# A hybrid attention and mixture-of-experts trunk on one core: unread products moved, norm weights spread by TensorE, up words of 25 experts on ScalarE's queue

## The edit

The row of the first norm's weights comes as 4 KB and is spread over the partitions by two products with a row of ones, into PSUM, where VectorE reads it; before, a DMA wrote it to all 128 partitions (512 KB). Five unread products at the start become two, eight ahead of layer 1 become four, one in the router goes, two after the masks become one, and three are put in front of the last expert's up products. The up weights of experts 4 to 16 and 20 to 31 (25 of 32, in each layer) are issued by ScalarE on its own queue, right after it sees that the gate and up products of expert e - 3 are done; those of gate and down stay on SyncE's.

```diff
+UP_ON_ACT = [e for e in range(PLACES + 1, E) if not LISTED <= e < LISTED + PLACES]
...
+        gain_row = view("gain_row", gain_mix, 0, (D,), rows=1)
+        ones_row = view("ones_row", hT, D, (P,), rows=1)
...
+            sp.dma_start(gain_row, A["norm_mix"][0:1, :]).then_inc(gain_mix_in, 16)
             for t in range(TT):
                 sp.dma_start(x[:, t, :], A["x"].rearrange("b (t p) d -> p (b t) d", p=P)[:, t, :]).then_inc(x_in[t], 16)
-                if t == 0:
-                    sp.dma_start(gain_mix[:, :], A["norm_mix"][0:1, :].broadcast_to((P, D))).then_inc(gain_mix_in, 16)
             sp.dma_start(tab[:, :], A["tables"]).then_inc(tab_in, 16)
...
                     expert(l, e, 0)
-                    expert(l, e, 1)
+                    if e not in UP_ON_ACT:
+                        expert(l, e, 1)
                     sp.wait_ge(down_done, l * E + before + 1)
...
                     sp.wait_ge(gu_done, l * E + e - PLACES + 1)
-                    for i in range(2):
-                        expert(l, e, i)
+                    expert(l, e, 0)
                     sp.wait_ge(down_done, l * E + e - PLACES + 1)
...
+            pool.memset(ones_row, 1.0).then_inc(ones_row_ready, 1)
             pool.memset(eps_c[:, :], EPS).then_inc(eps_ready, 1)
...
+            pe.wait_ge(ones_row_ready, 1)
+            pe.wait_ge(gain_mix_in, 16)
+            for half in range(2):
+                pe.matmul(psS[:, half, :], ones_row, gain_row[:, half * 512:half * 512 + 512], start=True, stop=True).then_inc(gain_psum, 1)
             pe.wait_ge(x_in[0], 16)
-            keep_warm(psO[:, 0, :], 5, x[:, 0, 0:P], x[:, 0, 0:S])
+            keep_warm(psO[:, 0, :], 2, x[:, 0, 0:P], x[:, 0, 0:S])
...
                 if l:
-                    keep_warm(psA[:, 0, :], 8)
+                    keep_warm(psA[:, 0, :], 4)
...
                 router(0)
-                keep_warm(psO[:, 0, :], 1)
                 transposes(l, 1, 1)
...
                 pe.matmul(psO[0:1, 1, S:S + E], ones[:, 0:1], mask[:, 1, :], start=False, stop=True).then_inc(rank_psum, 1)
-                keep_warm(psO[:, 0, :], 2)
+                keep_warm(psO[:, 0, :], 1)
...
                     if e == E - 1:
                         combine_three()
+                        keep_warm(psA[:, 1, :], 3)
                     pe.wait_ge(arrives[0], loaded)
                     pe.wait_ge(arrives[1], loaded)
...
+                def next_up(e):
+
+                    if place_of(e) == LATE:
+                        act.dma_start(late_home(1), weights_of(l * E + e, 1)).then_inc(late_in[1], 16)
+                    else:
+                        slot = 3 * place_of(e) + 1
+                        act.dma_start(kn(slot), weights_of(l * E + e, 1)).then_inc(slot_in[slot], 16)
+
...
                     act.wait_ge(gu_done, n + 1)
+                    if e + PLACES in UP_ON_ACT and e != TWICE:
+                        next_up(e + PLACES)
                     act.activation(sg[:, :], psT[:, e % 2, 0:P], ACT.Silu).then_inc(sg_ready, 1)
...
                         act.wait_ge(twice_pe, l * 3 + 2)
+                        next_up(TWICE + PLACES)
...
-                dve.wait_ge(gain_mix_in, l * 16 + 16)
+                if l:
+                    dve.wait_ge(gain_mix_in, l * 16 + 16)
+                else:
+                    dve.wait_ge(gain_psum, 2)
...
-                        dve.scalar_tensor_tensor(h[:, t, c], row, rs[:, t:t + 1], gain_mix[:, c], ALU.mult,
-                                                 ALU.mult).then_inc(h_ready, 1)
+                        gain = gain_mix[:, c] if l else psS[:, half, :]
+                        dve.scalar_tensor_tensor(h[:, t, c], row, rs[:, t:t + 1], gain, ALU.mult, ALU.mult).then_inc(h_ready, 1)
```

More of the change, by code:

```diff
@@ L371, in build @@
         gain_free = sem("gain_free")
+        gain_psum = sem("gain_psum")
+        ones_row_ready = sem("ones_row_ready")
         bias_row = sem("bias_row")
@@ L514, in gate_tile, with weights_of, late_home @@
             return u, kn(u % RING)[:, :, g % 4 * P:(g % 4 + 1) * P], ring_r[u % RING][:, :, g % 4 * P:(g % 4 + 1) * P]
+        def weights_of(index, i):
+            name = ("w_exp_gate", "w_exp_up", "w_exp_down")[i]
+            return A[name].rearrange("l e a b -> (l e) a b")[ds(index, 1), :, :].rearrange("o (p k) n -> p (o k) n", p=P)
+        def late_home(i):
+            return late_down if i == 2 else late_gu[:, i, :, :]
         BIAS_SRC, CONSTS = 3, 3
```

## What the kernel has to compute

```python
def rms_norm(x, g):
    y = xf * lax.rsqrt(jnp.mean(xf * xf, axis=-1, keepdims=True) + RMS_EPS)
    return y * g

for l in range(DEPTH):                                   # DEPTH = 2
    h = rms_norm(x, norm_mix[l])
    proj = h @ w_in[l]                                   # 1024 x 4352
    dq, dk, dv, wq, wk, wv, gates = jnp.split(proj, IN_SPLITS, axis=-1)
    o_diff = diff_attention(...)                         # 4 heads, dense
    o_win = window_attention(...)                        # 8 query heads, |i-j| <= 128
    gate_diff, gate_win = jnp.split(jax.nn.sigmoid(gates), 2, axis=-1)
    merged = gate_diff * (o_diff @ w_branch_diff[l]) + gate_win * (o_win @ w_branch_win[l])
    x = x + merged @ w_out[l]
    x = x + hier_moe(rms_norm(x, norm_ffn[l]), ...)      # top-1 group of 4, top-2 of 8 experts
return rms_norm(x, norm_final)

def expert_block(xb, e):                                 # E = 32
    hid = jax.nn.silu(xb @ w_gate[e]) * (xb @ w_up[e])   # 1024 -> 512
    return hid @ w_down[e]                               # 512 -> 1024
```

## Baseline

| | |
|---|---|
| time before | 1278.66 us, median of 3 runs (1276.8 to 1282.25) |
| profiled execution | 1280.8 us, span 1279.0 us, granted clock 0.905 |
| TensorE busy | 963.8 us (75%) |
| VectorE, ScalarE busy | 448.1 us (35%), 320.5 us (25%) |
| read from HBM | 464.62 MB, 364 GB/s over the span |
| chain that ended last | DMA 53%, PE 41% |
| up weights (2 MB), issue to landing | 38.1 us (ring), 37.3 us (late), median |

### Profiler output for the unedited kernel

How to read it: one execution, slowest core, us unless ns; L and a number is a source line. 1 busy time by engine, 2 the same in 40 slices (tenths; PEclk the granted TensorE clock), 3 DMA queues, 4 the chain that set the end, 5 groups by cost and what they waited for, 6 DMA issues and landing times.

```text
span 1279.0 us, 22353 instructions
## 1 busy us (share of the span) xinstructions
PE 963.8 (75%) x9928; PEld 673.1 (53%) x9928; DVE 448.1 (35%) x914; ACT 320.5 (25%) x702; POOL 13.4 (1%) x27
## 2 busy tenths in 40 slices
PE   7999999966566556666799999998655656665575
PEld 6998985433324324333389989764433323332332
DVE  5588763221122121111165888623212111111111
ACT  5468642110000100010164785321010001010001
POOL 1100000000000000000010000000000000000000
PEclk9999999987888788888899999999878888788888
DMA  9954379999999999999997343899999999999995
GB/s 330 369 212 141 141 311 395 428 425 429 426 428 426 425 428 426 429 425 429 400 371 260 124 185 146 332 416 426 427 427 427 428 426 427 427 427 427 427 426 234
DMA packets 56915, 467.18 MB, mean 365 GB/s; under 512 B 4089, under 2 KB 6197, under 8 KB 31472
## 3 DMA queue, kind: packets, MB, share of 16 engines
q1 hardware_dynamic: 55232, 460.16, 87.1%
q0 software_dynamic: 1584, 5.55, 1.4%
HBM read 464.62 MB, written 1.07 MB: 364 GB/s over the span
## 4 chain that ended last, share of the span: by engine, by line
DMA 53%; PE 41%; ACT 2%; DVE 2%; SPq 1%; issue 1%; DVEq 0%
DMA late<-in_w_exp_up_dram 29%; DMA ring<-in_w_exp_up_dram 23%; PE psT L857 11%; PE psT L869 2%; PE psA L767 2%; PE psT L767 2%; PE psT L768 2%; PE psT L769 2%; PE psA L768 2%; PE psA L769 2%; PE psA L950 1%; PE psA L951 1%; PE psA L952 1%; PE psS L1030 1%; PE psS L806 1%; PE psO L726 1%
## 5 line engine op out<-in xcount | busy, mean ns | idle before, releaser
L1931 DVE TENSOR_TENSOR late<-moe,psT 128x128 f32<-128x128 f32 x64 | 24.0, 375 | 513.9 <-ACT moe L1470 513.8
L857 PE MATMUL psT<-ring,hT 128*32 128x256 f32 x1280 | 103.4, 494 | 93.7 <-DMA ring<-in_w_exp_up_dram 82.5
L857 PE MATMUL psT<-ring,late 128*32 128x256 f32 x1536 | 109.5, 448 | 68.5 <-DMA ring<-in_w_exp_up_dram 67.3
L1470 ACT ACTIVATE moe<-psT 128x128 f32<-128x128 f32 x64 | 17.8, 278 | 524.9 <-PE psT L857 524.9
L857 PEld LDWEIGHTS psT<-ring,hT 128*32 128x32 f32 x1280 | 54.3, 141 | 141.4 <-issue 129.4
L857 PEld LDWEIGHTS psT<-ring,late 128*32 128x32 f32 x1536 | 64.4, 128 | 111.3 <-issue 92.8
L869 PE MATMUL psT<-ring,late 128*32 128x256 f32 x1408 | 85.1, 382 | 36.9 <-DVE late L1933 30.7
L1483 ACT ACTIVATE hT<-psT 32x256 f32<-32x256 f32 x124 | 46.3, 374 | 215.9 <-PE psT L869 215.2
L1948 DVE COPY hT<-psT 32x256 f32<-32x256 f32 x124 | 52.6, 424 | 113.3 <-PE psT L869 112.5
L857 PE MATMUL psT<-late 128*32 128x256 f32 x640 | 56.5, 529 | 44.9 <-DMA late<-in_w_exp_up_dram 44.9
L869 PEld LDWEIGHTS psT<-ring,late 128*32 128x32 f32 x1408 | 42.4, 109 | 81.3 <-DVE late L1933 51.7
(11 more groups left out here) (359 smaller groups left out, 1685.8 us busy)
## 6 DMA issues: line engine op xcount, KB each, us to landing
ring<-in_w_exp_down_dram SPq DMA_DIRECT2D x44, 2048.0 KB, 39.3
ring<-in_w_exp_gate_dram SPq DMA_DIRECT2D x42, 2048.0 KB, 33.6
ring<-in_w_exp_up_dram SPq DMA_DIRECT2D x42, 2048.0 KB, 38.1
late<-in_w_exp_up_dram SPq DMA_DIRECT2D x20, 2048.0 KB, 37.3
late<-in_w_exp_gate_dram SPq DMA_DIRECT2D x20, 2048.0 KB, 32.8
late<-in_w_exp_down_dram SPq DMA_DIRECT2D x18, 2048.0 KB, 39.5
ring<-in_w_in_dram SPq DMA_DIRECT2D x16, 2048.0 KB, 23.5
ring<-in_w_out_dram SPq DMA_DIRECT2D x4, 2048.0 KB, 8.1
```

Source lines behind the costliest of these rows:

```text
L857: m = pe.matmul(psT[SLOTS * g:SLOTS * (g + 1), b, 0:2 * P], x_cols(k), gu[:, :, k, g * P:(g + 1) * P], start=(k == 0), stop=(k == KD - 1))
L1470: act.activation(sg[:, :], psT[:, e % 2, 0:P], ACT.Silu).then_inc(sg_ready, 1)
L1931: dve.tensor_tensor(hid_rows, by_row(sg[:, :]), by_row(psT[:, e % 2, P:2 * P]), ALU.mult).then_inc(hid_ready, 1)
```

## Timing with the edit

The kernel needs nearly the same time, 0.49% more.

| | before | after |
|---|---|---|
| time, median of 17 runs each | 1278.43 us (1276.52 to 1282.25) | 1284.33 us (1281.65 to 1286.77) |
| span of the profiled execution | 1279.0 us | 1285.0 us |
| granted clock, mean of the profiled execution | 0.905 | 0.894 |
| ups in ring slots, issue to landing (median) | 38.1 us | 15.1 us (34 on ScalarE's queue) |
| gates in ring slots, issue to landing (median) | 33.6 us | 35.9 us |

The ratio is 1.0049, 95% interval 1.0042 to 1.0057: slower by about 6 us.

A forecast was written before the change was run, and what follows sets the result against it. It took DMA at 427 GB/s to bound most of the changed stretch. Gains of 1.3, 1.5 and 5.2 us, together 8 us, gave 1270.7 us; about 4 us taken back for the second queue gave 1274.5 us, range 1265 to 1283.

The forecast's parts named there:

- 2.8 us from the start and the router: Kernel start: x issued ahead of spread norm weights, 1.3 us; router: unread products dropped, about 1.5 us in both layers.
- 5.2 us from a clock held up ahead of the last up: Before each layer's last up: three products fill half of 3.01 us idle, giving full clock, 2.6 us per layer.
- 4 us given back: Layer ends: early ups make TensorE the limit over the last two experts; about 4 us lost in both layers together.
- DMA sets the pace in the middle and a second queue doesn't change the rate: From 240 to 440 us: DMA busy share 1.01 at 427 GB/s; moving 25 ups removes no byte, so the rate stays.
- the way named as the strongest to end slower: Over the 800 us DMA bounds: two queues cost 1.5% of rate, 12 us, about 1286 us; slower by over 0.5%: 0.10.
- starts the last up some 2 to 4 us late: Layer end: gates and downs come every 9.8 us, TensorE needs about 11.7 us; the three products, 1.3 us, are paid.

## Afterwards

### Why the prediction was wrong

It said 1274.5 us, within 1265 to 1283, by this sum of gains and one loss against the 1278.66 us of before: 2.8 us from the start and the router, 5.2 us from a clock held up ahead of the last up (the block of gate and up products of expert 31, the last of its layer), 4 us given back because TensorE ends late when the second queue brings the ups early. The kernel took 1284.33 us, 5.9 us more than before.

**The main cause.** The move of the last three up transfers (experts 29, 30, 31 of each layer) to ScalarE's queue costs about 11 us in this kernel. The changed kernel took 1284.33 us; with all ups back on SyncE's queue it took 1273.42 us; with only the last three back, 1273.61 us; with only the last three moved, 1284.96 us. The 22 others cost nothing: DMA bounds that stretch at 427 GB/s with one queue or two.

**How it comes about.** The DMA engines share their time between the queues: by the trace's packet records, while the last up weights are transferred (1237 to 1247 us) ScalarE's queue moves 208 GB/s and SyncE's 216 GB/s, and an up in a ring slot lands 15.1 us after its issue (median) where it took 38.1 us on SyncE's queue. The Trainium skill, DMA: Bandwidth & Descriptors, section Queues, rings and completion order, states that each engine takes turns between the queues it has work for, packet by packet; the trace agrees. On one queue 12 MB follow the down of expert 29 (gate, up, down of experts 30 and 31); with the ups already in, only 8 MB do. So that down lands 4 MB, or 9.8 us at 427 GB/s, nearer to the end of the transfers. The landings in layer 1 show it: before the change those weights land 29.4 us ahead of the last down weights of the layer (1235.56 and 1264.95 us), after it 19.6 us ahead (1247.39 and 1267.00 us). From it the gate of expert 31 needs 6 MB more, 14.7 us. TensorE's work from there to the last up takes 21.2 us in the trace after: down of 29, x into PSUM and combine weights, up and down of 30, combine, unread products. The difference, 6.5 us, is what the last up is late in each layer: it starts 6.5 us (layer 0) and 6.7 us (layer 1) after its last weights have landed, at 626.94 and 1262.08 us, and with one queue 0.1 us after. Between the traces of the changed kernel and of that with one queue it starts 6.6 us later in layer 0 (633.48 and 626.85 us) and 13.1 us later in layer 1 (1268.76 and 1255.67 us). The medians differ by 10.9 us, as this profiled execution after, 1286.77 us, lies 2.4 us above its median.

**What the products have to do with it.** Without the three unread products in front of the last up, moving the 25 ups costs 6.2 us (1275.44 us on one queue, 1281.63 us with the ups on ScalarE's; in that trace the last up starts 3.1 and 5.5 us after its last weights have landed), and on the kernel before 7.0 us (1278.6 and 1285.59 us). The products raise this to 10.9 us, because they gain 2.0 us on one queue and cost 2.7 us with two. So the measured account is 2.7 us gained by start and router, 6.2 us lost by the move and 2.7 us lost by the products: 6.2 us slower, where the kernel was 5.9 us slower.

**The prediction point by point.**

- *DMA sets the pace in the middle and a second queue doesn't change the rate*: right, 427 GB/s in both. So the way named as the strongest to end slower, a loss of rate of 1.5% with a time of about 1286 us, wasn't what happened; that its time lies near the measured one is chance.
- *The second queue brings the ups early, and TensorE becomes the limit at the end*: right in kind. The step that failed is its size, "starts the last up some 2 to 4 us late", with 4 us taken back in both layers together. It counted TensorE's work from the start of expert 30 to the end of its combine, 11.7 us, and left out what had to follow the late down of expert 29: that down, at the low clock after its wait (3.64 us instead of 1.93 us, granted clock 0.50 from 1246 to 1252 us), and 4.9 us of products for x and the combine weights. The whole chain is 21.2 us with the 1.4 us of unread products, the last up is 6.5 us late per layer, and the term is 11 us with these products and 6.2 us without. The sum was also short of its own pieces: 2 to 4 us and 1.3 us of paid products in each of two layers are 6.6 to 10.6 us, not 4.
- *Three unread products keep the clock up and give 5.2 us*: the mechanism is there where the last up waits for its weights, but smaller. On one queue they gave 2.0 us (1275.44 us without, 1273.42 us with them). The 5.2 us were read from one profiled execution of before, in which the last up was slow in both layers (6.34 and 6.30 us); on one queue without the products it was slow in one of the two layers of the profiled execution. The times point the same way: 9 runs with the products lie within 1.1 us, 10 runs without them within 4.8 us, as they would if the last up were slow in some executions and not in others. One execution of each kernel was profiled, so this is not shown. And with the ups on the second queue the idle time that the products were to fill is gone, the last up is at full clock without them (3.66 us), and they cost 2.7 us (1281.63 us without, 1284.33 us with them). The sum booked as a gain what is a cost in this kernel.
- *Start and router give 2.8 us*: right in size, within wide bounds. With the queue and the three products undone the kernel took 1275.44 us against 1278.12 us of before, 2.7 us, with an interval of 0.5 to 3.8 us; this includes four unread products fewer ahead of layer 1, for which the sum had no term. The first projection products start 1.35 us sooner and the first expert's up 1.7 us sooner.
- *Faster by over 0.5% or within it at 9 in 10, range up to 1283 us*: the ratio of 1.0049 is just within 0.5%, but the time is outside the range, which was too narrow on the slow side. The sum had one term against the change, and that one was sized by a part of the chain.

With one queue the other parts gain 4.7 us (1273.42 against 1278.12 us), and the second queue's last three transfers turned this into a loss.

### What to carry to other kernels

Where DMA bounded this stage, the order of its transfers moved nothing in the middle, but it set how close together the last ones landed. Count the bytes behind each of the last transfers and the compute behind the same one, up to the end, and let the larger of the two decide: an operand brought early pushes the others of its set late, and the work that needs all of them bunches up at the end. Unread products that keep the clock up paid only where there was idle time to fill, so look again at their place when another edit moves the waits. And a term read from the trace of one execution is worth what it is in the median: compare the profiled time with the spread of the others first (1280.8 us against a median of 1278.43 us here).

### What the runs showed of the hardware that was not expected

- The clock after the same idle time is not the same from one place and run to the next. After 2.05 us of idle an up of 64 products took 3.66 us before the change and 5.27 us with one queue and no three products; after 3.00 to 3.01 us the last up took 6.30 to 6.35 us, after 1.72 us and less an up took 3.66 us each time it is shown here. The Trainium skill, TensorE: Matmul & The Clock Gate, section What's actually happening, says that the monitor's window runs freely, so the point at which the clock changes varies from run to run; no run here isolates that, and the 5.27 and 3.66 us are in keeping with it.
- One slow up can shield the next: on one queue without the three products, the 1.6 us lost there shortened the following idle time to 1.48 us, and the last up ran at full clock. So filling a wait brought less than the slow block behind it suggests: 2.0 us for two waits, not 2.6 us for each.
- Two queues with large transfers split the rate nearly in half, 208 and 216 GB/s from 1237 to 1247 us, though with one queue the rate is 427 GB/s as well.
